# Reordering the router stretch between the last cross-attention and the experts of an encoder step

## The chip, the cores and the metric

One Trainium2 chip, one of its cores. The metric is the device time of one execution in microseconds (us). A profiled execution is recorded instruction by instruction; its span runs from the first to the last instruction. Engines: PE is TensorE, with PEld its weight loads; DVE is VectorE, ACT is ScalarE, POOL is GpSimd, SP is SyncE, which here only issues DMAs.

## The reference, cut

One step of a two-layer encoder over 320 tokens (256 of a prompt, 64 of a running stream), width 1024. Layer 0 ends in a dense SwiGLU, layer 1 in a mixture of 8 experts, two per token:

```
x = x + cross_attn(rms_norm(x, norm_xattn[l]), ...)
h = rms_norm(x, norm_ffn[l])
logits = h @ router                          # 320 x 8
top_v, top_i = top_k(logits, 2)
gates = softmax(top_v)
out = sum over e of gate_full[:, e] * (silu(h @ w1[e]) * (h @ w3[e])) @ w2[e]
x = x + out
```

All of it is float32. Each expert's three weights are 1024 x 2816 or its transpose.

## The kernel before

The activations stand transposed: `xT` holds the residual stream as 8 chunks of 128 features by 320 tokens, `hT` the normed input of a sub-layer in the same form. Tokens form three blocks of 128, 128 and 64. Every engine has its own hand-written list of instructions, and semaphores join them. PSUM has eight banks; `plan` gives each use of a bank a key, such as `("xo", 1, m)` or `"rank"`. `start(key)` waits until the bank's earlier use was freed, `full` waits for a result, `freed` marks a bank as read, and `read` waits for that mark.

**The stretch that changes.** The last projection of the second cross-attention, `("xo", 1, m)` for m = 0 to 7, gives 8 chunks that VectorE adds to `xT` (`residual`). ScalarE scales each new chunk to `hT` (`squares(5)`), and GpSimd sums the squares for the norm. The norm's root is applied late, per token. Between the projections TensorE runs `token_chunk(c)` (from line 1183), two chunks behind: line 1187 adds chunk c's part of the router logits, one bank for each block (5, 6, 7), and line 1193 turns the chunk into token rows, which go to `hnat` in two halves. `keep_clock(n)` (line 1176) runs n matmuls whose result nobody reads; 26 of them stand around the last two chunks.

Then VectorE copies the logits, takes the top two (`MAX8`, `FIND_INDEX8`) and forms `eq` and `chosen`, which mark each token's experts. TensorE counts with `rank` (how many tokens before this one chose the expert, line 1384) and `load` (tokens of each expert, line 1388), then sums the norm (`norm_by_token(5)`) and turns `xT` into token rows, `xnat`, six groups of four turnings. VectorE makes slot numbers of `rank` (`over`, `row`) and from `row` the `onehot`: 1 where a token sits in a slot of expert 0. `gather_first` (from line 1395) multiplies `hnat` by `onehot` on TensorE (line 1408) and so collects expert 0's tokens as `xg`, in two halves, and their roots as `r0` (line 1413). For the other experts, GpSimd scatters `marks` and rows of `hnat` to `slots` in memory and loads one expert's rows ahead (`load_slots`).

**The experts.** `moe_pass` runs 33 parts of 1 MB of weights for each expert. SyncE loads them into a ring of 11 places, and the first part waits for the last use of the projection's weights, `full(sp, LAST_USE["xo1"])`, which is `("xo", 1, 7)`. ScalarE splits each part into a high half (`high`, line 1913), VectorE into a low half (`low`, line 2573), and TensorE multiplies (lines 1439, 1443 and 1457). Before the first part TensorE waits until every bank is free:

```
gather_first()
for b in range(8):
    pe.wait_ge(bank_free[b], uses_of[b])
with pe.Fori(0, E) as i:
    moe_pass(i)
```

`gather_first` of before waits for `read(pe, "rank")`, `read(pe, "load")`, all of `hnat` and three `onehot`. VectorE frees the bank of `load` at line 2581, which stands behind `low(0, 0)` in its list.

Of the kernel before, what the change touches and what calls it, by code (L numbers as in the profile page):

```python
# [36 lines left out]
P = 128  # L37
D = 1024
KC = D // P
# [58 lines left out]
def build(nc, a):  # L98
# [192 lines left out]
    rank = split(take(24), 3)  # L291
# [4 lines left out]
    load = take(8)  # L296
# [45 lines left out]
    def plan_xattn(l):  # L342
        for h in range(XH):
            plan(("xq", l, h), "proj")
            if h == 0:
                plan_norm((1, 4)[l])
        for h in range(XH):
            plan(("xqn", l, h), "misc")

        plan_scores = lambda b: [plan(("xs", l, b, k), "misc") for k in range(2)] if b < 3 else None  # L350
        plan_scores(0)
        plan_scores(1)
        for b in range(3):
# [8 lines left out]
        if l:  # L362
            plan_token_chunk(6)
            plan_token_chunk(7)

    def plan_token_chunk(c):
        if c == 0:
            for b in range(3):
                plan(("logit", b), 5 + b)
        if c % 4 == 0:  # L370
            for b in range(3):
                plan(("hnat", b, c // 4), 2 + b)

# [130 lines left out]
    plan("rank", 5)  # L504
    plan("load", 6)
    plan(("norm", 5), 7)
    XNAT_BANK = [(0, 3), (1, 2), (4, 7)]
    for b in range(3):
        for k in range(2):
            plan(("xnat", b, k), XNAT_BANK[b][k])  # L510
    plan("r0", 7)
# [206 lines left out]
    def _(pool):  # L718
# [120 lines left out]
        sum_squares(4)  # L839
        sum_squares(5)  # L840
# [58 lines left out]
    def _(pe):  # L899
# [220 lines left out]
        def xattn(l):  # L1120
# [44 lines left out]
            for m in range(KC):  # L1165
                project_parts(("xo", l, m), XO[l] + m // 2, m % 2 * P, m, oxT, 4)
                if l and m >= 2:
                    token_chunk(m - 2)
            if l:
                keep_clock(6)  # L1170
                token_chunk(6)
                keep_clock(4)
                token_chunk(7)
                keep_clock(16)

        def keep_clock(n):

            read(pe, ("xo", 1, 6))
            for i in range(n):
                mm(bank[0][:, 0:T], oxT[0][:, i % 4, 0:P], oxT[0][:, i % 4, :], start=True, stop=True)  # L1180

        def token_chunk(c):
            pe.wait_ge(sg("h_ready"), 2 * KC + c + 1)
            for b, (t0, n) in enumerate(BLOCKS):
                key = ("logit", b)
                out = start(key) if c == 0 else bank[use[key][0]]
                ins = mm(out[0:n, 0:E], hT[:, c, t0:t0 + n], routr[:, c], start=c == 0, stop=c == KC - 1)
                if c == KC - 1:
                    end(ins, key)
# [187 lines left out]
        xattn(1)  # L1377
        pe.wait_ge(sg("chosen"), 1)
        out = start("rank")
        for b in range(3):  # L1380
            for bb in range(b + 1):
                lhs = ones if bb < b else const[:, C_UT:C_UT + P]
                rows = BLOCKS[bb][1]
                ins = mm(out[:, b * E:(b + 1) * E], lhs[0:rows], chosen[0:rows, bb], start=bb == 0, stop=bb == b)
        end(ins, "rank")
        out = start("load")
        for b, (t0, n) in enumerate(BLOCKS):
            ins = mm(out[:, 0:E], ones[0:n, :], chosen[0:n, b], start=b == 0, stop=b == 2)
        end(ins, "load")
        norm_by_token(5)  # L1390
        for b, (t0, n) in enumerate(BLOCKS):
            for k in range(2):
                transposes(("xnat", b, k), [(i * P, xT[:, 4 * k + i, t0:t0 + n]) for i in range(4)])

        def gather_first():

            read(pe, "rank")
            read(pe, "load")
            for b in range(3):
                for k in range(2):  # L1400
                    read(pe, ("hnat", b, k))
            pe.wait_ge(sg("onehot"), 3)
            pe.wait_ge(sg("xg_low"), 1)
            for half in range(2):
                for c in range(4):
                    at = (4 * half + c) * P
                    for b, (t0, n) in enumerate(BLOCKS):
                        ins = mm(GA[half][:, c * P:(c + 1) * P], hnat[0:n, b, at:at + P], onehot[0:n, b], start=b == 0, stop=b == 2)  # L1408
                ins.then_inc(sg("turned"), 1)
            pe.wait_ge(sg("root_by_token"), 2)  # L1410
            out = start("r0")
            for b, (t0, n) in enumerate(BLOCKS):
                ins = mm(out[:, 0:1], onehot[0:n, b], rnat[0:n, b:b + 1], start=b == 0, stop=b == 2)
            end(ins, "r0")
# [81 lines left out]
    def _(act):  # L1496
# [24 lines left out]
        def squares(n, tiles=None):  # L1521
# [6 lines left out]
            for c in range(KC):  # L1528
# [8 lines left out]
                if n == 5 and c == 5:  # L1537
                    token_rows(0, 0)

# [18 lines left out]
        def token_rows(b, k):  # L1558
            n = BLOCKS[b][1]
            out = full(act, ("hnat", b, k))  # L1560
            A(hnat[0:n, b, k * 512:(k + 1) * 512], out[0:n], ACT.Copy).then_inc(freed(("hnat", b, k)), 1)

# [351 lines left out]

        norm_root_by_token(5)
        high(0, 0)
        for b, (t0, n) in enumerate(BLOCKS):
            for k in range(2):
                key = ("xnat", b, k)
                out = full(act, key)  # L1920
                A(xnat[0:n, b, k * 512:(k + 1) * 512], out[0:n], ACT.Copy).then_inc(freed(key), 1)
# [55 lines left out]
        gathered_high(0, 0)  # L1977
        gathered_high(0, 1)
        high(0, 2)
# [20 lines left out]
    def _(dve):  # L2000
# [264 lines left out]
        def xattn(l):  # L2265
# [59 lines left out]
            for m in range(KC):  # L2325
                residual(("xo", l, m), m)
# [204 lines left out]
        for b, (t0, n) in enumerate(BLOCKS):  # L2531
            out = full(dve, ("logit", b))
            V.tensor_copy(logit[0:n, b], out[0:n, 0:E]).then_inc(freed(("logit", b)), 1)
        for b in range(3):
            read(dve, ("logit", b))
# [13 lines left out]
        link(V.tensor_copy(rank, split(out[:, 0:3 * E], 3)))  # L2549
# [4 lines left out]
        V.tensor_tensor(rank, rank, base, ALU.add).then_inc(freed("rank"), 1)  # L2554
        link(V.tensor_tensor(over[:, 0], over[:, 0], over[:, 1], ALU.add))
        read(dve, "rank")
# [6 lines left out]
        slot = const[:, C_IOTA:C_IOTA + P]  # L2563
        for b in range(3):
            ins = V.tensor_scalar(onehot[:, b], slot, row[:, 0, b:b + 1], None, ALU.is_equal)
        link(ins)
        for b in range(3):
            V.scalar_tensor_tensor(onehot[:, b], slot, row[:, 1, b:b + 1], onehot[:, b], ALU.is_equal, ALU.add) \
                .then_inc(sg("onehot"), 1)
        def low(i, u):  # L2570

            dve.wait_ge(sg("split_hi"), NP * i + u + 1)
            V.tensor_tensor(part[u % 3][1], RAW[u % DEEP], part[u % 3][0].bitcast(F32), ALU.subtract).then_inc(sg("split_lo"), 1)  # L2573

        link(V.tensor_tensor(gsel[:, 0], top8[:, :, 1], top8[:, :, 0], ALU.subtract))
        dve.wait_ge(sg("root_by_token"), 2)
        V.tensor_tensor(gsel[:, 0], gsel[:, 0], rnat[:, 0:3], ALU.mult).then_inc(sg("gate_pre"), 1)
        low(0, 0)
        out = full(dve, "load")
        link(V.tensor_copy(load, out[:, 0:E]))  # L2580
        V.reduce_max(maxload, load, axis=AX.X).then_inc(freed("load"), 1)
        dve.wait_ge(freed("load"), use["load"][1] + 1)
# [12 lines left out]

        def gathered_low(i, half):
            dve.wait_ge(sg("xg_high"), 2 * i + half + 1)
            c = slice(4 * half, 4 * half + 4)
            V.tensor_tensor(xg[1][:, c], split(GA[half], 4), xg[0][:, c].bitcast(F32), ALU.subtract).then_inc(sg("xg_low"), 1)
# [45 lines left out]
        gathered_low(0, 0)  # L2645
        gathered_low(0, 1)
        out = full(dve, "r0")
        V.tensor_copy(rsel[:, 0:1], out[:, 0:1]).then_inc(freed("r0"), 1)  # L2648
        low(0, 1)
# [45 lines left out]
```

## Time and profile before

| | |
|---|---|
| median of 3 runs | 1594.99 us (1594.74 to 1598.92) |
| the profiled execution | 1594.11 us, its span 1592.4 us |
| busy share: PE, DVE, ACT, POOL | 95%, 67%, 55%, 9% |
| mean granted clock of TensorE | 0.983 |
| memory traffic | 393 MB, mean 247 GB/s |

A busy share is the union of an engine's instructions over the span. The chain of work is followed back from the last instruction: at each step to what released it. A row of a timeline or a chain begins with its start in us from the span's start and its length. The table by stretch gives busy time of each engine and the number of its instructions, the clock that TensorE was granted as a share of full speed, the share of the DMA engines and GB/s.

### The profile page before, as it was taken

What the parts mean: (1) busy time and instruction counts of PE and PEld (TensorE: products, weight loads), DVE (VectorE), ACT (ScalarE), POOL (GpSimd) and SP (SyncE); (2) the same over time, 40 slices, a digit from 0 to 9 for tenths busy, and PEclk for the clock granted to TensorE, in tenths of its full rate; (3) what the DMA queues carried; (4) which work ended last, traced back from release to release, by engine and by line L of the source; (5) the groups of instructions that cost most, each with busy time, mean ns of one, the idle gap of its engine ahead of it and who ended that gap; (6) DMA issues with size and microseconds to landing.
All of it is one profiled execution on the core that took longest, in us unless ns stands there. A gap on an engine that the chain in (4) does not pass through costs nothing.

```text
span 1592.4 us, 22107 instructions
## 1 busy us (share of the span) xinstructions
PE 1517.8 (95%) x7941; PEld 1258.9 (79%) x7941; DVE 1073.4 (67%) x1032; ACT 881.5 (55%) x978; POOL 142.3 (9%) x158
## 2 busy tenths in 40 slices
PE   6999999899999999899999999999999999999995
PEld 5997557699999964578878888888888888888884
DVE  4667323554554416746458988888888888888884
ACT  3454113543343233445457777777777777777773
POOL 2012002120000011101140010100001010010100
PEclk9999999989999999999989999999999999999998
DMA  8432323245553479301099999999999999999991
GB/s 272 163 110 87 132 74 128 60 131 154 139 155 109 145 261 280 113 4 53 22 390 397 387 385 389 382 389 391 384 388 376 388 361 389 387 364 388 361 337 48
DMA packets 240832, 393.13 MB, mean 247 GB/s; under 512 B 11507, under 2 KB 110406, under 8 KB 240742
## 3 DMA queue, kind: packets, MB, share of 16 engines
q1 hardware_dynamic: 234326, 372.59, 65.7%
q0 software_dynamic: 6448, 19.80, 4.3%
q8 instruction: 33, 0.54, 0.1%
q14 instruction: 25, 0.20, 0.0%
HBM read 367.38 MB, written 26.28 MB: 247 GB/s over the span
## 4 chain that ended last, share of the span: by engine, by line
PE 80%; DVE 4%; ACT 3%; issue 2%; DMA 1%; DVEq 0%; POOL 0%; POOLq 0%; ACTq 0%
PE bank L1439 28%; PE bank L1457 14%; PE bank L1213 10%; PE bank L946 5%; PE bank L1234 4%; PE bank L1049 4%; PE bank L1247 3%; PE bank L1443 3%; PE bank L931 2%; PE bank L922 1%; PE bank L1467 1%; ACT part L1913 1%; PE bank L1155 1%; PE bank L1297 1%; PE bank L1408 1%
## 5 line engine op out<-in xcount | busy, mean ns | idle before, releaser
L2573 DVE TENSOR_TENSOR part<-view,part 128x2048 fp32r<-128x2048 f32 x264 | 604.5, 2291 | 87.5 <-ACT part L1913 87.0
L1913 ACT ACTIVATE part<-view 128x2048 fp32r<-128x2048 f32 x264 | 506.5, 1919 | 134.2 <-PE bank L1439 84.9
L1439 PE MATMUL bank<-part,xg 128*128 128x512 f32 x1920 | 452.7, 393 | 1.1 <-DVE view L2648 1.1
L1439 PEld LDWEIGHTS bank<-part,xg 128*128 128x128 f32 x1920 | 359.9, 189 | 75.6 <-issue 1.2
L1457 PE MATMUL bank<-part,hidT 128*128 128x512 f32 x1056 | 248.0, 390 | 6.8 <-DVE hidT L2610 6.8
L1457 PEld LDWEIGHTS bank<-part,hidT 128*128 128x128 f32 x1056 | 197.6, 188 | 49.2 <-DVE part L2573 8.1
L1213 PE MATMUL bank<-hT,ffn_w 128*128 128x320 f32 x1056 | 158.3, 313 | 2.6 <-DVE view L2052 2.6
L1213 PEld LDWEIGHTS bank<-hT,ffn_w 128*128 128x128 f32 x1056 | 157.7, 191 | 3.1 <-DVE view L2052 2.9
L946 PE MATMUL bank<-h,e_tile 128*128 128x320 f32 x576 | 88.6, 314 | 7.1 <-DVE e_tile L2022 3.7
L946 PEld LDWEIGHTS bank<-h,e_tile 128*128 128x128 f32 x576 | 85.7, 190 | 9.8 <-DVE e_tile L2022 4.7
L1234 PE MATMUL bank<-gT,ffn_w 128*128 128x320 f32 x528 | 77.6, 309 | 0.0
L1234 PEld LDWEIGHTS bank<-gT,ffn_w 128*128 128x128 f32 x528 | 77.5, 188 | 0.0
L2258 DVE TENSOR_TENSOR ffn_w<-view,ffn_w 128x2048 fp32r<-128x2048 f32 x22 | 50.4, 2292 | 31.7 <-ACT ffn_w L1760 31.7
L794 POOL TENSOR_TENSOR view<-view 128x320 f32<-128x320 f32 x35 | 34.2, 977 | 410.0 <-ACT view L1536 409.3
L922 PE MATMUL bank<-view,view 128*128 128x128 f32 (+4 forms) x345 | 46.5, 286 | 22.9 <-DMA view<-in_x_sample 9.3
L1247 PE MATMUL bank<-view,view 128*128 128x512 f32 (+1 forms) x144 | 66.3, 599 | 1.2 <-DMA view<-in_attn_w_in 1.2
L922 PEld LDWEIGHTS bank<-view,view 128*128 128x128 f32 (+4 forms) x345 | 38.2, 138 | 36.8 <-issue 10.2
L1760 ACT ACTIVATE ffn_w<-view 128x2048 fp32r<-128x2048 f32 x22 | 42.1, 1913 | 36.7 <-PE bank L1213 36.7
L1943 ACT ACTIVATE hidT<-bank 128x512 fp32r<-128x512 f32 (+1 forms) x48 | 27.1, 564 | 59.5 <-PE bank L1467 59.5
L1049 PE MATMUL bank<-view,view 128*128 128x512 f32 x128 | 58.0, 601 | 1.3 <-DVE view L2175 1.3
L2022 DVE TENSOR_TENSOR e_tile<-view,e_tile 128x1024 fp32r<-128x1024 f32 x24 | 31.1, 1296 | 35.3 <-ACT e_tile L1516 35.3
L863 POOL DMA_DIRECT2D view<-marks x8 | 4.3, 538 | 562.8 <-DVE view L2604 562.8
(303 smaller groups left out, 1598.7 us busy)
## 6 DMA issues: line engine op xcount, KB each, us to landing
view<-in_moe_w SPq DMA_DIRECT2D x528, 512.0 KB, 9.1
view<-in_ffn_w SPq DMA_DIRECT2D x44, 512.0 KB, 5.2
slots<-view SPq DMA_DIRECT2D x5, 2560.0 KB, 21.3
view<-in_even_w_in SPq DMA_DIRECT2D x6, 2048.0 KB, 10.2
view<-in_ffn_w SPq DMA_DIRECT2D x8, 1408.0 KB, 6.2
view<-in_attn_w_in SPq DMA_DIRECT2D x3, 2048.0 KB, 8.0
view<-in_xattn_w_k SPq DMA_DIRECT2D x2, 2048.0 KB, 10.4
view<-in_xattn_w_v SPq DMA_DIRECT2D x2, 2048.0 KB, 8.6
```

The lines of the kernel that those rows point to most:

```text
L922: ins = nc.tensor.transpose(out[0:n, at:at + rows], x, ident[0:rows, 0:rows])
L946: ins = mm(out[:, 0:T], w[j][:, k], rhs, start=k == 0 and n == 0, stop=k == kc - 1 and n == 2)
L1049: ins = mm(out, hT[:, k, c * P:(c + 1) * P], w[:, k], start=k == 0, stop=k == KC - 1)
L1213: ins = mm(bank[2 * s + w][:, 0:T], w_parts[s][y][:, at:at + P], hT_parts[x][:, k], start=k == 0 and n == 0, stop=k == KC - 1 and n == 2)
L1234: ins = mm(bank[4 + 2 * q + t][:, 0:T], w_parts[t][y][:, k * P:(k + 1) * P], gT[x][:, 11 * s + k], start=s == 0 and k == 0 and n == 0, sto ...
L1247: ins = mm(out[0:n, :], hT[:, k, t0:t0 + n], w[:, k], start=k == 0, stop=k == KC - 1)
L1439: ins = mm(H[g][w], xg[x][:, at], part[u % 3][r][:, (2 * c + w) * 512:(2 * c + w + 1) * 512], start=begin and n == 0, stop=done and n == 2)
L1443: ins = mm(bank[7], xg[x][:, at], part[u % 3][r][:, c * 512:(c + 1) * 512], start=begin and n == 0, stop=done and n == 2)
L1457: ins = mm(Y[half], hidT[x][:, 2 * t + c], split(part[u % 3][r], 2)[:, c, half * 512:(half + 1) * 512], start=g == 0 and t == 0 and c == 0 ...
L1913: A(part[u % 3][0], RAW[u % DEEP], ACT.Copy).then_inc(sg("split_hi"), 1)
L2258: V.tensor_tensor(w_parts[s][1], W13[s], w_parts[s][0].bitcast(F32), ALU.subtract).then_inc(sg("w13_low"), 1)
L2573: V.tensor_tensor(part[u % 3][1], RAW[u % DEEP], part[u % 3][0].bitcast(F32), ALU.subtract).then_inc(sg("split_lo"), 1)
```

## The change

- The logits of all three blocks share one bank (5). The 26 `keep_clock` matmuls become 2, on other data, behind the last chunks. Logits of chunks 5, 6 and 7 run ahead of their turnings.
- The six groups of `xnat` are spread (`stream_rows(b, k)`): (0, 0) and (1, 0) behind projections 5 and 6, (2, 0) ahead of the rank, (0, 1) and (1, 1) ahead of the gather, (2, 1) inside it. VectorE copies (1, 0), ScalarE the others.
- `rank` and `load` become one accumulation in one bank: one matmul of all three blocks and three with `ones`, then one copy.
- `onehot` is made from `rank` and `chosen` of expert 0, one operation a block. The third block is used at 128 rows: GpSimd zeroes the unused rows of `hnat`. `gather_first` no longer waits for `load`.
- `r0` moves between the halves of the gather. Slot numbers, counts and marks move behind `low(0, 1)`. ScalarE's exponential of the gates and its table load move behind the gather, `high(0, 1)` between its halves.

```diff
             for m in range(KC):
                 project_parts(("xo", l, m), XO[l] + m // 2, m % 2 * P, m, oxT, 4)
-                if l and m >= 2:
-                    token_chunk(m - 2)
+                if l and 2 <= m < 7:
+                    token_logits(m - 2)
+                    token_rows(m - 2)
+                if l and m in (5, 6):
+                    stream_rows(m - 5, 0)
             if l:
-                keep_clock(6)
-                token_chunk(6)
-                keep_clock(4)
-                token_chunk(7)
-                keep_clock(16)
+                for c in range(5, KC):
+                    token_logits(c)
+                for c in range(5, KC):
+                    token_rows(c)
...
         def keep_clock(n):
-            read(pe, ("xo", 1, 6))
+            read(pe, ("xo", 1, 7))
             for i in range(n):
-                mm(bank[0][:, 0:T], oxT[0][:, i % 4, 0:P], oxT[0][:, i % 4, :], start=True, stop=True)
+                mm(bank[1][:, 0:T], hT[:, 0, 0:P], hT[:, i, :], start=True, stop=True)
+
+        def stream_rows(b, k):
+            t0, n = BLOCKS[b]
+            transposes(("xnat", b, k), [(i * P, xT[:, 4 * k + i, t0:t0 + n]) for i in range(4)])
...
         xattn(1)
+        stream_rows(2, 0)
+        keep_clock(2)
         pe.wait_ge(sg("chosen"), 1)
         out = start("rank")
-        for b in range(3):
-            for bb in range(b + 1):
-                lhs = ones if bb < b else const[:, C_UT:C_UT + P]
-                rows = BLOCKS[bb][1]
-                ins = mm(out[:, b * E:(b + 1) * E], lhs[0:rows], chosen[0:rows, bb], start=bb == 0, stop=bb == b)
+        mm(out[:, 0:3 * E], const[:, C_UT:C_UT + P], chosen.rearrange("p b e -> p (b e)"), start=True, stop=False,
+           skip_group_check=True)
+        for b, (t0, n) in enumerate(BLOCKS):
+            ins = mm(split(out[:, (b + 1) * E:4 * E], 3 - b), ones[0:n], chosen[0:n, b:b + 1].broadcast_to([n, 3 - b, E]),
+                     start=False, stop=b == 2, skip_group_check=True)
         end(ins, "rank")
-        out = start("load")
...
         norm_by_token(5)
-        for b, (t0, n) in enumerate(BLOCKS):
-            for k in range(2):
-                transposes(("xnat", b, k), [(i * P, xT[:, 4 * k + i, t0:t0 + n]) for i in range(4)])
+        stream_rows(0, 1)
+        stream_rows(1, 1)
 
         def gather_first():
-            read(pe, "rank")
-            read(pe, "load")
+            read(pe, "logit")
+            read(pe, ("xnat", 2, 0))
...
+                    for b in range(3):
+                        if half == 0 and c == 0:
+                            pe.wait_ge(sg("onehot"), b + 1)
+                        ins = mm(GA[half][:, c * P:(c + 1) * P], hnat[:, b, at:at + P], onehot[:, b], start=b == 0, stop=b == 2)
+                ins.then_inc(sg("turned"), 1)
+                if half == 0:
...
+                    end(ins, "r0")
+                    stream_rows(2, 1)
```

ScalarE:

```diff
-        norm_root_by_token(5)
         high(0, 0)
-        for b, (t0, n) in enumerate(BLOCKS):
-            for k in range(2):
...
-        act.wait_ge(sg("gate_pre"), 1)
-        A(gsel[:, 1], gsel[:, 0], ACT.Exp).then_inc(sg("gate_exp"), 1)
-        nc.scalar.preload_act_table(ACT.Silu)
-        high(0, 1)
+        stream_rows(2, 0)
+        norm_root_by_token(5)
+        stream_rows(0, 1)
+        stream_rows(1, 1)
...
         gathered_high(0, 0)
+        high(0, 1)
         gathered_high(0, 1)
+        stream_rows(2, 1)
+        act.wait_ge(sg("gate_pre"), 1)
+        A(gsel[:, 1], gsel[:, 0], ACT.Exp).then_inc(sg("gate_exp"), 1)
+        nc.scalar.preload_act_table(ACT.Silu)
         high(0, 2)
```

VectorE, behind `chosen`:

```diff
         out = full(dve, "rank")
-        link(V.tensor_copy(rank, split(out[:, 0:3 * E], 3)))
+        V.tensor_copy(rank_load, out[:, 0:4 * E]).then_inc(freed("rank"), 1)
+        read(dve, "rank")
+        slot = const[:, C_IOTA:C_IOTA + P]
+        for b in range(3):
+            V.tensor_scalar(onehot[:, b], slot, rank[:, b, 0:1], chosen[:, b, 0:1], ALU.is_equal, ALU.mult) \
+                .then_inc(sg("onehot"), 1)
...
+        low(0, 0)
+        link(V.tensor_tensor(gsel[:, 0], top8[:, :, 1], top8[:, :, 0], ALU.subtract))
+        dve.wait_ge(sg("root_by_token"), 2)
+        V.tensor_tensor(gsel[:, 0], gsel[:, 0], rnat[:, 0:3], ALU.mult).then_inc(sg("gate_pre"), 1)
+        gathered_low(0, 0)
+        out = full(dve, "r0")
+        V.tensor_copy(rsel[:, 0:1], out[:, 0:1]).then_inc(freed("r0"), 1)
+        low(0, 1)
```

## Rows read from the trace of the kernel before

**Rows 1.** The page, chain of work: shares of the span by engine.

```profile
PE 80%; DVE 4%; ACT 3%; issue 2%; DMA 1%; DVEq 0%; POOL 0%; POOLq 0%; ACTq 0%
```

**Rows 2.** The chain in order of time, 786 to 920: start, us, what.

```profile
792.36 0.56 PE bank L1187 x6
792.92 0.48 PE bank L1193 x3
...
796.92 2.35 PE bank L1180 x16
799.27 1.33 PE bank L1384 x12
...
801.46 0.74 PE bank L975 x6
...
806.33 1.28 issue
807.61 8.51 PE bank L1408 x48
...
818.06 19.33 PE bank L1439 x72
```

**Rows 3.** The chain, 676 to 700: fp32 matmuls of 320 columns, two calls.

```profile
692.70 1.08 PE bank L1304 x4
```

**Rows 4.** VectorE's timeline, 768 to 850: start, us, line, tiles, idle before.

```profile
796.05 0.59 DVE L2533 COPY view<-bank 128x8 f32<-128x8 f32 x3 [3.16 <-PE bank L1187]
...
800.64 0.18 DVE L2549 COPY view<-bank 128x24 f32<-128x24 f32 x1 [2.29 <-PE bank L1384]
...
802.31 0.67 DVE L2565 TENSOR_SCALAR view<-view,view 128x128 f32<-128x128 f32 x3
...
807.35 0.16 DVE L2581 TENSOR_REDUCE view<-view 128x1 f32<-128x8 f32 x1
...
817.38 0.15 DVE L2648 COPY view<-bank 128x1 f32<-128x1 f32 x1
```

**Rows 5.** ScalarE's timeline, 768 to 850.

```profile
792.92 0.56 ACT L1535 ACTIVATE view<-view,view 128x320 f32<-128x320 f32 x1 [1.86 <-DVE view L2052]
...
803.00 1.91 ACT L1913 ACTIVATE part<-view 128x2048 fp32r<-128x2048 f32 x1
804.82 2.98 ACT L1921 ACTIVATE view<-bank 128x512 f32<-128x512 f32 x6
...
807.91 1.28 ACT L1924 ACT_TABLE_LOAD   x1
809.20 1.91 ACT L1913 ACTIVATE part<-view 128x2048 fp32r<-128x2048 f32 x1
...
816.14 0.60 ACT L1929 ACTIVATE xg<-bank 128x512 fp32r<-128x512 f32 x1 [3.63 <-PE bank L1408]
```

**Rows 6.** The table by stretch: the gather, the MoE's start, the turnings before the gather.

```profile
807.61:816.12 8.51, 8.51 (x49) 6.58 (x49) 1.76 (x12) 4.07 (x5) 4.91 (x5) 1.00 1.06 388
817.00:823.90 6.90, 5.84 (x14) 4.58 (x15) 4.93 (x4) 1.80 (x2) 5.98 (x4) 0.51 1.00 349
...
803.40:806.80 3.40, 2.93 (x15) 2.23 (x13) 2.58 (x5) 3.40 (x6) 0.00 (x0) 0.50 1.05 388
```

**Rows 7.** Line 689 with its landings, 792.3 to 793.25: part 0's two loads.

```profile
L689 SPq DMA_DIRECT2D view<-in_moe_w x2: 367/418/468, 792.4 to 792.8; - x2
...
DMA to landing us min/median/max: 3.8/4.3/4.8
```

**Rows 8.** Line 689 with its landing, 841.1 to 844.5: part 17's second load.

```profile
L689 SPq DMA_DIRECT2D view<-in_moe_w x1: 3577/3577/3577, 841.0 to 841.0; - x1
...
DMA to landing us min/median/max: 14.5/14.5/14.5
```

**Rows 9.** ScalarE's timeline, 860 to 866: the split of part 17.

```profile
862.93 1.92 ACT L1913 ACTIVATE part<-view 128x2048 fp32r<-128x2048 f32 x1 [0.23 <-PE bank L1457]
```

**Rows 10.** GpSimd's timeline, 786 to 915: the load of expert 1's slots.

```profile
840.88 0.54 POOL L857 DMA_DIRECT2D view<-slots x1 [9.92 <-DMA total<-view]
```

More of the change, by code:

```diff
@@ L290, in build @@
     chosen = split(take(24), 3)
-    rank = split(take(24), 3)
+    rank_load = take(32)
+    rank = split(rank_load[:, 0:24], 3)
+    load = rank_load[:, 24:32]
     over = take(48).rearrange("p (k b e) -> p k b e", k=2, b=3)
@@ L295, in build @@
     gsel = take(12).rearrange("p (n b) -> p n b", b=3)
-    load = take(8)
     maxload = take(1)
@@ L372, in plan_token_chunk, with plan_stream_rows @@
                 plan(("hnat", b, c // 4), 2 + b)
+    STREAM_BANK = [(6, 7), (7, 3), (6, 4)]
+    def plan_stream_rows(b, k):
+        plan(("xnat", b, k), STREAM_BANK[b][k])
     for b in range(3):
@@ L503, in build @@
     plan_xattn(1)
[L504 to L508, printed above, removed]
-        for k in range(2):
-            plan(("xnat", b, k), XNAT_BANK[b][k])
-    plan("r0", 7)
+    plan_stream_rows(2, 0)
+    plan("rank", 0)
+    plan(("norm", 5), 1)
+    plan_stream_rows(0, 1)
+    plan_stream_rows(1, 1)
+    plan("r0", 1)
+    plan_stream_rows(2, 1)
     COLS = [512] * 5 + [256]
@@ L839, in _ @@
         sum_squares(4)
+        full(pool, ("xq", 1, 3))
+        pool.memset(hnat[TS:P, 2], 0.0).then_inc(sg("zeros_set"), 1)
+        pool.wait_ge(sg("zeros_set"), 4)
         sum_squares(5)
@@ L1406, in gather_first @@
                     at = (4 * half + c) * P
-                    for b, (t0, n) in enumerate(BLOCKS):
[L1408 to L1414, printed above, removed]
+                    for b in range(3):
[4 more added lines that the diff above has]
+                if half == 0:
+                    pe.wait_ge(sg("root_by_token"), 2)
+                    out = start("r0")
+                    for b, (t0, n) in enumerate(BLOCKS):
+                        ins = mm(out[:, 0:1], onehot[0:n, b], rnat[0:n, b:b + 1], start=b == 0, stop=b == 2)
+                    end(ins, "r0")
+                    stream_rows(2, 1)
         def turn_selected(i):
@@ L1538, in squares @@
                     token_rows(0, 0)
+                if n == 5 and c == 6:
+                    stream_rows(0, 0)
         def norm_root(n):
@@ L1561, in token_rows, with stream_rows @@
             A(hnat[0:n, b, k * 512:(k + 1) * 512], out[0:n], ACT.Copy).then_inc(freed(("hnat", b, k)), 1)
+        def stream_rows(b, k):
+            n = BLOCKS[b][1]
+            key = ("xnat", b, k)
+            out = full(act, key)
+            A(xnat[0:n, b, k * 512:(k + 1) * 512], out[0:n], ACT.Copy).then_inc(freed(key), 1)
         def root(key, out, x):
@@ L1913, in high @@
             A(part[u % 3][0], RAW[u % DEEP], ACT.Copy).then_inc(sg("split_hi"), 1)
+        high(0, 0)
+        stream_rows(2, 0)
         norm_root_by_token(5)
[L1916 to L1921, printed above, removed]
-        act.wait_ge(sg("gate_pre"), 1)
-        A(gsel[:, 1], gsel[:, 0], ACT.Exp).then_inc(sg("gate_exp"), 1)
-        nc.scalar.preload_act_table(ACT.Silu)
-        high(0, 1)
+        stream_rows(0, 1)
+        stream_rows(1, 1)
         def gathered_high(i, half):
@@ L2325, in xattn @@
             for m in range(KC):
+                if l and m == 7:
+                    key = ("xnat", 1, 0)
+                    out = full(dve, key)
+                    V.tensor_copy(xnat[:, 1, 0:512], out).then_inc(freed(key), 1)
                 residual(("xo", l, m), m)
@@ L2529, in _ @@
         xattn(1)
[L2531 to L2535, printed above, removed]
+        out = full(dve, "logit")
+        V.tensor_copy(logit[:, 0:2], split(out[:, 0:2 * E], 2))
+        V.tensor_copy(logit[0:TS, 2], out[0:TS, 2 * E:3 * E]).then_inc(freed("logit"), 1)
+        read(dve, "logit")
         for b, (t0, n) in enumerate(BLOCKS):
@@ L2553, in _ @@
         base = const[:, C_BASE:C_BASE + E].unsqueeze(1).broadcast_to([P, 3, E])
-        V.tensor_tensor(rank, rank, base, ALU.add).then_inc(freed("rank"), 1)
+        V.tensor_tensor(rank, rank, base, ALU.add)
         link(V.tensor_tensor(over[:, 0], over[:, 0], over[:, 1], ALU.add))
-        read(dve, "rank")
         link(V.tensor_tensor(rank, rank, over[:, 0], ALU.add))
@@ L2562, in _ @@
         V.tensor_copy(row_at.bitcast(I32), row).then_inc(sg("rows_ready"), 1)
[L2563 to L2582, printed above, removed]
+        gathered_low(0, 1)
+        link(V.reduce_max(maxload, load, axis=AX.X))
         V.tensor_copy(flag[0:1, 0:1], maxload[0:1, :]).then_inc(sg("flag_ready"), 1)
@@ L2594, in _ @@
         V.tensor_tensor(mark[:, :, 1, 1], gsel[:, 1], gsel[:, 2], ALU.mult).then_inc(sg("mark_ready"), 1)
[L2596 to L2599, printed above, removed]
         def hidden(i, g):
@@ L2643, in moe_last @@
                 after_part(i, u)
[L2645 to L2649, printed above, removed]
         low(0, 2)
```

34 lines of the change are left out of this document (19 added, 15 removed).

## The prediction

> **What bounds the kernel now.** I read the page's chain of work first: TensorE carries 80% of it [rows 1], so the time falls only where TensorE starts something earlier. The change lies in the stretch between the last chunk of the second cross-attention (`("xo", 1, 7)`) and the first MoE matmul, so the next view is that chain in order of time [rows 2]. The reader is to see three things there. First, 16 matmuls of line 1180 (`keep_clock`) run for 2.35 us and end at 799.27, where the first rank matmul starts: work without a result stands on the path. Second, the turnings ahead of the gather (line 922) end at 806.33, and the first gather matmul waits to 807.61. The chain calls this "issue"; the timeline of VectorE names it: the bank of `load` is freed by line 2581, at 807.35 + 0.16 = 807.51 [rows 4]. `gather_first` waits for that bank, and line 2581 is queued on VectorE behind `low(0, 0)`. So the gather waits for the expert counts, which it doesn't use. Third, the gather (line 1408) takes 8.51 us from 807.61, and the MoE starts at 818.06, which is 0.53 us after VectorE's copy of `r0` (817.38 + 0.15).
>
> Two more views show what an earlier start meets. The table by stretch has TensorE at 0.51 of its clock from 817.0 to 823.9, about the lower of its two levels, 1.2 GHz of 2.4 [rows 6]: 5.84 busy us at half speed, some 2.9 us lost. And the loads: part 17 of the first expert was issued at 841.0 and landed 14.5 us later, at 855.5 [rows 8]; ScalarE splits it at 862.93 [rows 9]. These 7.4 us are the smallest lead that I found among the 33 parts of expert 0.
>
> **The change part by part.** Each part is priced in the profiled execution.
>
> *Ahead of the last projection.* Two groups of four turnings (`stream_rows(0, 0)` and `(1, 0)`) now stand before xo 7. Price of a turning of the same form at the full clock: three in 0.48 us (line 1193), 0.16 each [rows 2], so 0.64 a group. xo 7 therefore ends at 792.36 + 1.28 = 793.64 instead of 792.36. SyncE waits for exactly this end before it loads the first expert's weights, so every load starts 1.28 later. The two ACT and DVE copies of these groups fall into their engines' waits for the xo residuals; if that cover failed, each would cost 0.5 to 0.6.
>
> *Logits.* Chunks 5 and 6 (0.56 each [rows 2]) run from 793.64 to 794.76. Chunk 7 needs ScalarE's scaled rows, which ended at 792.92 + 0.56 [rows 5], now 1.28 later, 794.76 too. So the last logits run to 795.35; before, they stood behind ten `keep_clock` matmuls, and the three copies that read them ended at 796.05 + 0.59 = 796.64 [rows 4]. With two copies in place of three I put their end at 795.9, 0.7 earlier. `chosen` was ready by 799.27 at the latest (the rank matmuls started there), so it is ready by 798.5 now.
>
> *To the rank.* Behind the logits stand the turnings of chunks 5 to 7 (3 x 0.48), `stream_rows(2, 0)` (0.64) and two fp32 `keep_clock` matmuls, priced by line 1304, of the same form: four instructions in 1.08 [rows 3]. 795.35 + 1.44 + 0.64 + 1.08 = 798.5. The rank takes 8 instructions instead of 12 in 1.33, so 0.89, and gives the load too (line 1388's six go): 799.4. VectorE copies the result at about 799.45; before at 800.64 [rows 4]. Three compares then make the one-hot (before: three of line 2565 in 0.67, behind ten other operations [rows 4]): all ready by 800.4.
>
> *To the gather.* norm 0.74, two groups of turnings 1.28: TensorE is free at 801.45. Against it stands ScalarE: the first part's second DMA started at 792.8 and landed 4.8 later, 797.6 [rows 7], now 798.9; its split takes 1.91 [rows 5]; the copy of `("xnat", 2, 0)`, which frees the bank that `gather_first` needs, takes about 0.55 (six in 2.98 [rows 5]): 801.35. Both ends meet; the gather starts at 801.45 instead of 807.61, **6.15 earlier**. Queued behind that wait on TensorE is the whole MoE, so each us by which the first part lands later costs one.
>
> *Gather to MoE.* 8.51 for the gather, and inside it now `r0` (0.74, by the six one-column matmuls of line 975 [rows 2]; at most 0.95) and `stream_rows(2, 1)` (0.64): its end is 801.45 + 9.9 = 811.35. Before the MoE all banks must be free, and the last to come free is now that of `("xnat", 2, 1)`: ScalarE's copy stands behind `gathered_high(0, 1)`, 0.02 + 0.60 + 0.50, by line 1929 and the six copies [rows 5]: 812.45. With the 0.53 us of before, the MoE starts at 813.0, **5.05 earlier** than 818.06. Bounds from the unknown prices: 4.6 to 5.6.
>
> *Moved behind the gather, costed at nothing.* `over`, `row`, `maxload` and the marks now stand on VectorE between or behind `low(0, 1)` and `gathered_low(0, 1)`; TensorE needs the second half of `xg` only 5.4 us into the MoE. POOL's marks and scatters start some 5 us later, and the load of the slots with them (before 840.88 [rows 10], then 846); its reader, the turning of the next expert's rows, stands behind parts 30 and over, after 863 in any case [rows 9]. POOL's zeroing of `hnat` stands before its last sum of squares, long ahead of the gather. ScalarE's table load, 1.28 [rows 5], now follows the copy at 812.45: exponential 0.2, table, split of part 2 from 813.95 to 815.85, its low part to 818.2; TensorE wants it at 813.0 + 5.44 = 818.4. This cover is 0.2 us thick.
>
> The row shows the next split starting at 809.20, right where the table load ends (807.91 + 1.28) [rows 5]. The Trainium skill, "ScalarE: Activation LUTs", section "What ACT_TABLE_LOAD costs", counts a drain of about 1.38 us on top; by that TensorE would wait some 1.2 us for part 2, and the gain would be 3.9. No drain is seen in the row, so I go by the row.
>
> **What is late next.** The lead of the loads. All loads come 1.28 later and the parts are used 5.05 earlier, so the 7.4 us shrink to 1.1. They also cap the gain: if the MoE's clock loss of 2.9 shrinks in its turn, only 7.4 - 1.28 = 6.1 us can be won in all before ScalarE waits for part 17. How much of the 2.9 stays isn't known: between nothing and all of it. I take about half a us of the 1.1 that the cap leaves. **Sum: 5.05 + 0.55 = 5.6 us**, between 4.6 and 6.1.
>
> The profiled execution took 1594.11 with its 1592.4 us span, 0.9 below the median of the runs. 1594.11 - 5.6 = 1588.5 for it; against the median, 1594.99 - 5.6 = **1589.4 us**.
>
> **The rivals.**
> 1. *The loads cap it earlier.* If expert 0's parts land some 3 us later than reckoned (the scatter shares the DMA engines and now falls where no lead is left), ScalarE waits for raw parts, and about 3 us of the gain go: 1592.4. For it: 1.1 us of lead is little. Against it: the scatter's bytes are the same, and their delay is already in the 7.4.
> 2. *The gather doesn't start earlier than its other inputs.* If the first part lands late or `high(0, 0)` is late, the bank of `("xnat", 2, 0)` is what the gather waits for; 2.5 us late gives 1592. The change then wins only what the `load` wait cost.
> 3. *Slower: the clock falls before the gather.* The table by stretch shows the granted clock at 0.50, the lower level, from 803.4 to 806.8, behind 3 us of rank, load and norm matmuls of 1 to 8 columns (799.27 to about 802.2) [rows 2, 6]. The new order has 1.6 us of such work, but also 24 fewer `keep_clock` matmuls. If the clock falls there and stays low through the gather, its 8.51 us take up to twice as long: 5.6 gained, 8.5 lost, 1597.9. It decides from the point where the gather loses over 5.6 us. Against it: in the stretch of before the clock was back at 1.00 for the gather, after nothing but turnings [rows 6]. The Trainium skill, "TensorE: Matmul & The Clock Gate", section "Part 1: The HAM clock gate", says that the throttled state is the default and activity lifts it, which speaks for keeping such matmuls. The rows agree that the clock falls behind thin work.
> 4. *More than the cap.* If the clock holds at the MoE's start and the loads come 2 us better than reckoned, all 2.9 come back: 1594.99 - 8 = 1587.
>
> **How the numbers follow.** Forecast 0.56 (1588.6 to 1590.6, the bounds of the sum with the median's spread); loads 0.14; late gather input 0.10; clock before the gather 0.09 (half of it a part of the price, about 1594); better than the cap 0.11. 0.3%, or 4.8 us, is about what a measurement of this kernel can tell from no change: faster than 1590.2 are four fifths of the forecast (0.45), the last case (0.11) and little of the others (0.03): 0.59. Slower than 1599.8 would need the clock's case at its full price and more: 0.04. The rest, 0.37, is the same. The range from 1586.7 to 1594.4 leaves out part of the first tail and the slow end of the clock's case.
>
> **What would show it.** In the changed kernel: rank copy near 799.5; first gather matmul near 801.5; no wait for `load`; MoE start near 813.0, released by ScalarE's copy of `("xnat", 2, 1)`; ScalarE waiting for TensorE, not for DMA, at parts 10 to 20. Wrong it is if the gather starts after 803, if ScalarE waits for raw parts for more than 1 us, or if the clock's row through the gather reads 0.5.

## The result, and the profile after

The changed kernel takes **1585.92 us** (median of 8 runs, 1581.22 to 1588.94) against 1594.76 (8 runs). The ratio is 0.9942, with a 95% interval of 0.993 to 0.9954: 0.58% faster. The medians lie 8.8 us apart, where I forecast 5.6, and the time lies 0.8 us below the low end of the range. The direction and most steps came out, but one price was wrong by 3.1 us.

The chain of work in order of time, changed kernel (start, us, what), answers to [rows 2]. Lines 928 and 1207 turn, 1198 is the logits, 1188 `keep_clock`, 1396 and 1399 the rank, 981 the norm, 1421 the gather, 1427 `r0`, 1584 ScalarE's copy of `("xnat", 2, 1)`, 1454 and 1472 the experts, 1482 their turnings.

```profile
790.78 0.44 PE bank L928 x4
...
796.21 2.06 PE bank L1198 x18
798.27 1.82 PE bank L1207 x9
800.10 0.85 PE bank L928 x4
800.95 1.64 PE bank L1188 x4
802.59 0.14 PE bank L1396 x2
802.73 0.75 PE bank L1399 x6
803.48 0.74 PE bank L981 x6
804.23 1.02 PE bank L928 x8
805.25 2.68 PE bank L1421 x24
807.93 0.65 PE bank L1427 x6
808.58 0.56 PE bank L928 x4
809.13 2.69 PE bank L1421 x24
...
812.35 0.59 ACT view L1584
812.93 0.88 issue
813.82 16.61 PE bank L1454 x72
...
847.22 0.45 PE bank L1482 x4
...
854.09 12.59 DMA view<-in_moe_w
...
871.01 5.78 PE bank L1472 x24
```

Read it from the end of projection 7: 796.21 here, 792.36 before. From there to the first MoE matmul pass 813.82 - 796.21 = 17.6 us; before, 25.7 [rows 2]. The wait for `load` is gone. The gather, 8.51 us before, takes 2.68 + 2.69 = 5.4. The first 72 MoE matmuls take 16.61 where they took 19.33. And there is something new in the middle of expert 0: the chain goes through a DMA.

**Why the profile starts 3.9 us late.** Projection 7 ends 3.85 us later, and the change explains only 2 x 0.44 of it, the two groups of turnings. The rest lies in code that is the same in both kernels. The table by stretch (busy time of the engines, granted clock, DMA share, GB/s) has 655.2 to 672.3 of the changed kernel, in the second row, and then the same stretch of time in the kernel before. The first row, 798.6 to 802.0, is used further down: there the changed kernel turns its last chunks and runs `keep_clock`.

```profile
798.60:802.00 3.40, 3.40 (x15) 2.80 (x14) 1.43 (x13) 2.11 (x4) 0.03 (x1) 0.50 1.06 407
655.20:672.30 17.10, 17.10 (x50) 10.51 (x48) 10.87 (x28) 5.77 (x23) 3.02 (x2) 0.50 0.24 90
```

```profile
655.20:672.30 17.10, 14.70 (x82) 9.58 (x82) 16.13 (x36) 8.30 (x35) 3.03 (x2) 1.00 0.36 124
```

In this execution TensorE ran at half its clock, 1.2 GHz of 2.4, for 17 us of the sliding-window attention, and in that of before at the full one. In the profiles below, projection 7 ends between 790.5 and 796.5 in the five with the order of before, and between 791.2 and 797.7 in the eight with the changed order. So spans of single profiles can't be subtracted (1592.4 - 1586.9 = 5.5 is by chance near my 5.6). I read each stretch from projection 7 on, and the total from the medians.

**The loads.** The lead of a part is the time from its landing to the start of ScalarE's split. Line 692, part 17's second load, then ScalarE's timeline at its split, answer to [rows 8] and [rows 9]; then ScalarE's waits from 846 to 900 (us in total, times, longest):

```profile
L692 SPq DMA_DIRECT2D view<-in_moe_w x1: 4526/4526/4526, 835.5 to 835.5; - x1
...
DMA to landing us min/median/max: 21.9/21.9/21.9
```

```profile
857.46 1.92 ACT L1936 ACTIVATE part<-view 128x2048 fp32r<-128x2048 f32 x1 [1.73 <-DMA view<-in_moe_w]
```

```profile
ACT part L1936 <- DMA view<-in_moe_w: 9.3, 12, 1.7
```

The part landed at 857.4 and was split at once: the lead of 7.4 us is used up. Twelve splits wait for their loads, 9.3 us in all and 1.7 at most.

### The profile page after: what moved, and what is told of

It reads as the page before. It is cut to its first block, busy times and chain, and to the rows that moved or that the text cites. A ratio compares the mean times of both kernels' runs of the same rounds, so it can differ in the third digit from the quotient of the medians.

```text
span 1586.9 us, 22039 instructions
## 1 busy us (share of the span) xinstructions
PE 1513.8 (95%) x7909; PEld 1253.7 (79%) x7909; DVE 1071.9 (68%) x1028; ACT 881.2 (56%) x977; POOL 154.2 (10%) x159
## 4 chain that ended last, share of the span: by engine, by line
PE 80%; DVE 4%; ACT 3%; issue 2%; DMA 2%; SPq 0%; DVEq 0%; POOL 0%; POOLq 0%; ACTq 0%
PE bank L1454 27%; PE bank L1472 14%; PE bank L1227 10%; PE bank L952 5%; PE bank L1248 4%; PE bank L1055 4%; PE bank L1261 3%; PE bank L1458 3%; PE bank L937 2%; PE bank L928 2%; ACT part L1936 1%; PE bank L1482 1%; PE bank L1311 1%; PE bank L1161 1%; DMA view<-in_moe_w 1%
## 6 DMA issues: line engine op xcount, KB each, us to landing
slots<-view SPq DMA_DIRECT2D x5, 2560.0 KB, 21.3
```

## The experiments

In each profile I read the way from the end of projection 7 to the first MoE matmul, the gather, the first 72 MoE matmuls (16.3 us later in the MoE, where the clock is full) and the smallest lead among parts 1 to 32 of expert 0. Part 0, which ScalarE splits ahead of the gather, is left out: its lead was 5.4 us before, and nothing in the changed kernel, x2, x4 and x7. Each ratio is to the runs of before that were taken with it (medians 1594.1 to 1595.0).

| kernel | proj. 7 to MoE | gather, 48 instr. | first 72 | least lead, parts 1 to 32 | median us | ratio to before (95%) |
|---|---|---|---|---|---|---|
| before | 25.7 | 8.51 | 19.33 | 7.4 | 1594.76 | |
| changed | 17.6 | 5.37 | 16.61 | 0.0 | 1585.92 | 0.9942 (0.993 to 0.9954) |
| changed, again | 17.6 | 5.37 | 16.61 | 0.0 | 1585.55 | 0.9938 (0.9924 to 0.9951) |
| x1 | 15.9 | 5.37 | 18.24 | 7.8 | 1584.78 | 0.9921 (0.9895 to 0.9947) |
| x2 | 19.3 | 8.5 | 18.25 | 1.2 | 1586.75 | 0.9948 (0.9928 to 0.9969) |
| x3 | 24.2 | 6.95 | 18.23 | 3.3 | 1589.13 | 0.9958 (0.9944 to 0.9971) |
| x4 (leaves tokens out) | 21.2 | 8.30 | 19.02 | 3.7 | one run, 1591.14 | |
| x5 | 22.9 | 8.27 | 16.60 | 2.3 | 1590.47 | 0.9981 (0.9966 to 0.9996) |
| x6 | 25.7 | 8.51 | 19.39 | 12.7 | one run, 1595.05 | |
| x7 | 19.6 | 6.96 | 16.63 | 0.3 | 1589.31 | 0.9958 (0.9945 to 0.9972) |
| x8 | 17.3 | 7.03 | 16.64 | 7.3 | 1583.67 | 0.9933 (0.992 to 0.9946) |
| x9 | 13.8 | 5.37 | in two pieces | 5.2 | 1580.53 | 0.9906 (0.9883 to 0.9929) |
| x10 | 21.6 | 5.37 | 16.63 | 1.1 | 1587.48 | 0.9953 (0.9936 to 0.997) |

**Why is the gather faster? x2, x3 and x4.** x2 undoes the padding in the changed kernel:

```diff
-                    for b in range(3):
+                    for b, (t0, n) in enumerate(BLOCKS):
...
-                        ins = mm(GA[half][:, c * P:(c + 1) * P], hnat[:, b, at:at + P], onehot[:, b], start=b == 0, stop=b == 2)
+                        ins = mm(GA[half][:, c * P:(c + 1) * P], hnat[0:n, b, at:at + P], onehot[0:n, b], start=b == 0, stop=b == 2)
```

> The changed kernel with the third block of the gather at its 64 rows again. Theory (the gather is faster because all its matmuls have 128 rows): its 48 instructions take 8.5 us again in place of 5.4, the MoE starts 3.1 us later against xo 7, the lead of the loads grows by as much, so the 1.45 us of waits for raw parts vanish, and the time is 1.6 to 2 us above the changed kernel, about 1587.6. Rival (it is faster because it is cut in two by r0, or because of the clock): 5.4 us as before and about 1585.9.

x3 makes the same edit the other way round in the kernel before, with the zeroing of `hnat`:

```diff
         sum_squares(4)
+        full(pool, ("xq", 1, 3))
+        pool.memset(hnat[TS:P, 2], 0.0).then_inc(sg("zeros_set"), 1)
+        pool.wait_ge(sg("zeros_set"), 4)
         sum_squares(5)
...
-                        ins = mm(GA[half][:, c * P:(c + 1) * P], hnat[0:n, b, at:at + P], onehot[0:n, b], start=b == 0, stop=b == 2)
+                        ins = mm(GA[half][:, c * P:(c + 1) * P], hnat[:, b, at:at + P], onehot[:, b], start=b == 0, stop=b == 2)
```

> The kernel before with the padded third block alone (unused rows of hnat zeroed, gather at 128 rows). Theory (padding): gather 5.4 us in place of 8.5, MoE start 3.1 us earlier, smallest lead of the loads 7.4 - 3.1 = 4.3 us, so nothing is given back; time 1594.8 - 3.1 = 1591.7. Rival (the gather's speed comes from elsewhere): 8.5 us and 1594.8.

x4 takes all three blocks at 64 rows in the changed kernel, and so leaves out half the tokens of the two full blocks:

```diff
-hnat[:, b, at:at + P], onehot[:, b], start=b == 0
+hnat[0:64, b, at:at + P], onehot[0:64, b], start=b == 0
```

> The changed kernel with all three blocks of expert 0's gather at 64 rows; the other half of the tokens of the two full blocks is left out of expert 0, so its output differs. What of the padding pays: theory A (a change of the number of rows between matmuls costs, as a weight load of the other height waits for the running matmul): all the same height, so 48 instructions in 5.4 us, no idle weight loader. Theory B (matmuls of 64 rows are themselves slow): 8.5 us or more.

In x2 the gather takes 8.5 us again. The groups of the gather by form (line, engine, operation, tile, rows x columns, count | busy us, mean ns of one | idle us before them) show where. First the weight loader in the kernel before, then in the changed one, then in x2:

```profile
L1408 PEld LDWEIGHTS bank<-view,view 128*128 128x128 f32 x32 | 4.2, 190 | 2.6 <-issue 1.7
L1408 PEld LDWEIGHTS bank<-view,view 64*128 64x128 f32 x16 | 2.4, 184 | 1.0
```

```profile
L1421 PEld LDWEIGHTS bank<-view,view 128*128 128x128 f32 x48 | 5.5, 192 | 0.0
```

```profile
L1421 PEld LDWEIGHTS bank<-view,view 128*128 128x128 f32 x32 | 4.2, 190 | 1.2 <-issue 0.5
...
L1421 PEld LDWEIGHTS bank<-view,view 64*128 64x128 f32 x16 | 2.4, 184 | 1.0
```

With one height the weight loader never idles; with 128, 128 and 64 rows in turn it idles 0.12 us before each load of the other height (1.0 us over 8 such changes, and as much on the way back), and two starts at each change come 0.20 to 0.21 us after the one before instead of 0.112. x4 tells height from change. Its first half of the gather, at the full clock, from the chain:

```profile
803.56 2.87 PE bank L1421 x24
```

The 24 instructions of 64 rows take 2.87 us, the first of them after a change; the rest start 0.112 apart, as those of 128 rows. So 64 rows cost nothing by themselves, and the change of height costs: theory A, within its half at the full clock. The 5.4 us that it gave for all 48 didn't come, as the second half ran at half clock and took 5.43, most starts 0.213 apart. In x3 the clock was low for the first 13 instructions (0.213 apart), and the rest start 0.112 apart; x10, below, has the whole gather in 5.37 in the kernel before's order. On the times, x2 is 0.8 us above the changed kernel, where I had expected 1.6 to 2; the intervals overlap, so the times alone wouldn't show it. x3 gained more than the 3.1 us: by its interval 4.6 to 8.9 (its profile is of a run of 1595.36).

**What the wait for `load` was worth, and both together: x5 and x10.** x5 moves VectorE's reading of the counts, in the kernel before:

```diff
+        out = full(dve, "load")
+        link(V.tensor_copy(load, out[:, 0:E]))
+        V.reduce_max(maxload, load, axis=AX.X).then_inc(freed("load"), 1)
+        dve.wait_ge(freed("load"), use["load"][1] + 1)
         low(0, 0)
-        out = full(dve, "load")
...
```

> The kernel before with one edit: VectorE reads the expert counts (load) ahead of low(0, 0) in place of behind it. Theory (the gather waited 1.3 us for the bank of load alone): the gather starts right behind the turnings, about 1.2 us earlier against xo 7, the MoE too, loads still in the lead: 1594.9 - 1.2 = 1593.7. Rival (another input is as late, such as the one-hot or the norm's root): the wait stays within 0.3 us of 1.3 and the time is 1594.9.

The chain of x5 (line 922 turns, 1408 gathers, 1439 and 1457 are the experts):

```profile
802.94 2.77 PE bank L922 x24
805.71 8.27 PE bank L1408 x48
...
815.95 16.60 PE bank L1439 x72
...
849.35 0.44 PE bank L1467 x4
...
872.08 5.44 PE bank L1457 x24
```

The gather starts right behind the turnings: 1.28 us of "issue" are gone [rows 2]. The turnings take 2.77 where they took 4.13, since the clock stayed full, and projection 7 to MoE shrank by 2.85 in this profile. A full clock at the turnings wouldn't have shortened it without the edit. The chain of x3, which keeps the wait (line 925 turns):

```profile
806.30 2.77 PE bank L925 x24
809.07 2.65 issue
```

There the turnings take 2.77 too, and the wait grows to 2.65. In all three profiles that keep it (before, x3, x6) the gather starts 15.25 us behind projection 7, while the turnings take 4.13, 2.77 and 4.05. Without it the gather starts 12.6 us behind projection 7 in x5, and 14.3 in x10, whose turnings ran at the low clock (4.44). So the wait was worth 1.0 to 2.6 us, as the clock falls. The median fell 3.8 us, where I had expected 1.2; the ratio gives 0.6 to 5.4.

x10 has both, the edits of x3 and x5:

> The kernel before with two edits: the padded third block of the gather, and the counts (load) read ahead of low(0, 0). Theory (these two make most of the change's gain, 3.1 + 1.2 us, and the rest is the shorter way to the rank and the moved turnings): xo 7 to MoE about 21.3 us (25.7 before, less 3.1 and 1.3), no wait for raw parts in expert 0, time 1594.5 - 4.4 = about 1590. Rival (they hide each other, as the gather is then bound by another input): xo 7 to MoE above 22.3 us and 1591.5 or more.

```profile
804.77 5.37 PE bank L1412 x48
```

21.6 us from projection 7 to MoE, as expected (21.3): the two don't hide each other. The median is 1587.48, below the 1590 that I expected, so by the medians these two small edits make most of the change's gain. The least lead is 1.1 us, and no split waits for a load.

**Are the loads the bound? x1, x6 and the second profile.** x1 starts the loads of expert 0 when VectorE has split the last tile of the projection's weights, in the changed kernel:

```diff
-        full(sp, LAST_USE["xo1"])
+        sp.wait_ge(sg("tile_low"), len(TILES))
         load_expert(0, 0, first=True)
```

> The changed kernel with one edit: SyncE starts the first expert's loads when VectorE has split the last projection tile, not when TensorE has used it. Theory (in the changed kernel the lead of the loads is used up, ScalarE waits for raw parts from about part 17 to 30 of expert 0, and TensorE loses about 1.45 us by it): the first load starts 8 to 10 us earlier against xo 7, every part's lead is over 5 us, ScalarE waits for no DMA in expert 0, and the time falls by 1.4 to 2 us against the changed kernel, to about 1584.3. Rival (the waits come from the scatter's share of the DMA engines, whatever the lead): the waits of 1.4 us stay and the time is that of the changed kernel, about 1585.9.

```profile
793.85 2.06 PE bank L1198 x18
...
801.22 2.68 PE bank L1421 x24
...
809.75 18.24 PE bank L1454 x72
```

The loads start 9.5 us ahead of projection 7's end instead of at it. The least lead is 7.8, no split waits for a load, and the gather starts 7.4 us behind projection 7 instead of 9.0 (1.6 us of this is the clock, which was full here at the rank). So the waits came from the lead. The median is 1.1 us lower than the changed kernel's, where I had expected 1.4 to 2, with intervals that overlap.

x6 is the same edit in the kernel before:

> The kernel before with the early loads of x1. Theory (there the smallest lead is 7.4 us, so nothing waits for a load): lead over 12 us, no wait for raw parts before or after, xo 7 to MoE 25.7 us less what the clock at the turnings takes, time 1594.5. Rival (loads beside the projection disturb it, or some wait was a load): xo 7 to MoE changes by over 1 us with the clock alike.

The lead grows to 12.7 us and 25.7 us stay 25.7: there no load was late.

> The changed kernel once more, for a second profile: its first profile had the clock at half speed from 798.6 to 802.0, at the rank matmuls. Theory: from xo 7 to MoE 16.2 to 17.6 us, depending on where the clock is low; ScalarE waits for raw parts in the middle of expert 0 in either case, longer where the clock was full; median about 1586.

The second profile of the changed kernel repeats the first: 17.6 us, half clock at the rank, waits for loads, 1585.55.

**What the two `keep_clock` matmuls do: x7 and x8.** x7 leaves them out of the changed kernel, x8 also has the early loads:

```diff
         stream_rows(2, 0)
-        keep_clock(2)
         pe.wait_ge(sg("chosen"), 1)
```

> The changed kernel without its last two keep_clock matmuls. Theory (the lead of the loads caps the changed kernel): the rank matmuls start 0.7 us earlier against xo 7 where the clock is full, but the gather waits for the first raw part and its split, and what is left of the gain is given back by waits for raw parts, so the time stays within 0.5 us of 1585.9. Rival A (TensorE's own order is the bound): 0.8 to 1 us less. Rival B (these two matmuls hold the clock): the granted clock falls to half ahead of the gather and its 5.4 us double, 2 to 5 us more.

> The changed kernel with the early loads of x1 and without the two keep_clock matmuls. Theory (with the loads early the stretch is bound by TensorE and chosen): the rank matmuls wait for chosen, 0.6 to 0.8 us earlier than in x1, and all of it reaches the end: xo 7 to MoE 15.2 us, no wait for raw parts, time 0.7 us below x1, about 1584. Rival (clock): TensorE falls to half speed ahead of the gather, 16 us or more from xo 7 to MoE and the time 2 us or more above x1.

The table by stretch of x7, then its gather in the chain:

```profile
800.10:810.30 10.20, 10.20 (x50) 9.90 (x49) 4.90 (x20) 5.82 (x11) 0.02 (x1) 0.50 1.05 392
```

```profile
807.14 4.27 PE bank L1420 x24
...
812.62 2.69 PE bank L1420 x24
```

TensorE ran at half clock for 10.2 us, through the rank, the turnings and most of the first half of the gather: rival B of x7. The median is 3.4 us above the changed kernel's, though the intervals touch. In x8 the clock fell too, for 3.4 us, and the first half of the gather took 4.34; its median, 1583.67, is still not above x1's. In its profile the way to the MoE is 1.4 us longer than in x1, and the first 72 MoE matmuls are 1.6 shorter. So without these two matmuls the clock was low in the first half of the gather in both profiles; in the four profiles that keep them with the padded gather in this order (changed, again, x1, x9) both halves ran at the full clock. x4, which keeps them too, had a low clock in its second half. What that costs in the time isn't settled: 3.4 us in one pair and nothing in the other.

**A faster version: x9.** Behind the gather TensorE waits 2.0 us, for ScalarE's copy at 812.35 and the 0.88 after it. x9 has the early loads and takes that copy ahead:

```diff
         high(0, 1)
-        gathered_high(0, 1)
         stream_rows(2, 1)
+        gathered_high(0, 1)
```

> The changed kernel with the early loads of x1 and ScalarE's copy of the last turning, (xnat, 2, 1), ahead of gathered_high(0, 1) in place of behind it. Theory (behind the gather TensorE waits 2.0 us for that copy and for nothing else): the copy ends before the gather does, so the MoE starts 0.6 us behind the gather's end, 1.4 us earlier against xo 7 than in x1 (14.5 us where the clock is full), and with the loads early all of it stays: 1584.8 - 1.4 = 1583.4. Rival (the MoE's first parts wait for VectorE, whose order has the slot numbers before the second half's low part): TensorE waits at its third part instead, and the time is that of x1.

TensorE's timeline of x9:

```profile
802.33 2.84 PE L1421 MATMUL bank<-view,view 128*128 128x128 f32 x24
805.06 5.75 PE L1454 MATMUL bank<-part,xg 128*128 128x512 f32 x24
811.57 11.22 PE L1454 MATMUL bank<-part,xg 128*128 128x512 f32 x48 [0.77 <-DVE part L2584]
```

The MoE follows the gather without a gap, 13.8 us behind projection 7. The rival came true in part: the third part waits 0.77 us for VectorE. **1580.53 us**, ratio 0.9906 (0.9883 to 0.9929), is the lowest time of the study, below both kernels. Its interval overlaps that of x1, so the copy's own share is shown by the trace and not by the times.

## Why the prediction was wrong

**Right: what bounded it.** The wait for `load` was real; it took 1.28 us in the profile of before, and 1.0 to 2.6 were to be won there (x5, x10). The gather does start on TensorE's own order, ScalarE's copy of `("xnat", 2, 1)` does release the MoE, and the order of the steps held.

**Right within a few tenths: projection 7 to the rank.** The groups of turnings took 0.44, not 0.64. The logits' copies ended 2.3 us behind projection 7, as reckoned. The rank took 0.14 + 0.75 = 0.89, to the digit. Rank start: 4.86 us behind projection 7 by the sum, 4.7 in x1 at the full clock; in the profile of the changed kernel 6.4, since the clock fell at 798.6: `keep_clock` took 1.64 for 1.08, and the turnings ahead of it were slower too. The gather's start, 7.8 by the sum, was 7.4 in x1 and 9.0 in the changed kernel's profile. Behind the gather 2.0 us passed to the MoE, 1.65 by the sum.

**Wrong: "8.51 for the gather".** This is the step that failed. I carried the price of before over to a gather that I had described as changed, with the third block "at 128 rows", and costed the padding at nothing. It took 5.37, 3.1 us less. The cause, shown by x2 and x4, is the change of height between matmuls. The kernel before showed it: the groups by form have its weight loader idle before loads of both heights. I had read that line without the form. From the starts in that trace, two at each change are about 0.1 us late, so 16 changes x 0.2 us would have given the 3.1. The Trainium skill, "TensorEngine Tiling (Array Packing)", section "Tiling Modes", lists modes of 128 rows and of 64 rows, and says that a change of the tiling mode drains TensorE. The 0.12 us of idle weight loader at each change would fit that; no run here shows in which mode the matmuls ran. I hadn't weighed this rule.

**Wrong in size: the clock at the MoE's start.** I took 0.55 of the 2.9 us that the half clock cost there [rows 6]. The first 72 matmuls took 16.61 instead of 19.33, so 2.7 came back. It isn't always so: they took 18.2 in x1 and x3. With the unpadded gather they took 19.33, 19.39, 18.25 and 16.60, with the padded one 16.6 five times and 18.2 twice. Whether the padded gather ahead of the MoE has a part in that, these few profiles don't show; it would explain why x3 and x10 gained more than their stretch shows. How much of the 2.9 comes back in one execution is luck, as far as these runs go.

**Right in kind, wrong in size: the cap of the loads.** I expected the lead of 7.4 us to be the limit, at 6.1 us of gain. (It wasn't the smallest among the 33 parts: part 0 had 5.4. That one is used ahead of the gather and cost TensorE nothing here.) The limit is there: the lead at part 17 is zero in both profiles of the changed kernel, and that ScalarE waited over 1 us for raw parts was one of my signs of being wrong. What it took can be read from the chains. From the turn at 847.22 to line 1472 at 871.01 pass 23.79 us; the same way in x5, 849.35 to 872.08, is 22.73. With the 0.34 by which that group of line 1472 is longer, and 0.06 in the next, this is 1.45 us. So the gain came to 8.1 - 0.9 + 2.7 - 1.45 = 8.5 us (projection 7 to MoE, projection 7 later, clock, loads), and the measured 8.8 agrees. The cap stood 2.4 us higher than I put it. The loads of expert 0 began 0.9 later in place of 1.28, and part 17 landed 61.2 us behind the first load's start instead of 63.2 (855.5 - 792.4). Why 2 us less isn't settled. Part 17's second load was issued 39.3 us behind the first load's start instead of 48.6; the scatter spread longer (below); and GpSimd's load of the slots, 0.5 MB, was issued ahead of part 17's landing before (840.88 [rows 10]) and behind it in the changed kernel:

```profile
858.84 0.53 POOL L863 DMA_DIRECT2D view<-slots  x1 [9.69 <-DMA total<-view]
```

I had put it at 846; TensorE didn't wait for it.

**The rivals.** The fourth, "more than the cap" (1587, chance 0.11), is nearest to what happened, though not by its reasons alone. The first (loads cap it earlier) has its mechanism and the wrong size. The third, half clock ahead of the gather, appeared in x7 and x8, and cost the gather 1.6 and 1.7 us (6.96 and 7.03 for 5.37) where I allowed 8.5: the clock was back before the first half ended. ScalarE's table load took its 1.28 with nothing behind it:

```profile
813.03 1.28 ACT L2000 ACT_TABLE_LOAD   x1
814.33 1.92 ACT L1936 ACTIVATE part<-view 128x2048 fp32r<-128x2048 f32 x1
```

TensorE had part 2 in time. The drain of 1.38 us that the Trainium skill ("ScalarE: Activation LUTs", section "What ACT_TABLE_LOAD costs") adds isn't seen: the next split starts 0.02 us behind the load.

## What to carry to other kernels

Don't carry a duration over to an operation whose shape changes with the edit: split the row by form first, and look at the weight loader's idle time, since a chain of small matmuls can lose much to the changes of height (here 3.1 us on top of 5.4). A block padded with zeros can then make the whole chain faster. A wait that ends at a fixed time swallows what is won ahead of it, so remove the wait first. When a consumer starts earlier, write down its smallest lead over its loads and start the loads earlier in the same edit: here this, and one copy moved ahead of a conversion, were worth another 5 us by the medians.

## What the runs showed that I had not expected

GpSimd's issue of an indirect DMA takes longer while VectorE splits weights. GpSimd's timeline before, where VectorE is idle for the first row and splits from 817.45 to 821.9, and from 825.59 to 827.9:

```profile
815.08 0.91 POOL L846 DMA_INDIRECT marks<-view,view  x1 [0.30 <-issue]
...
817.51 3.06 POOL L853 DMA_INDIRECT slots<-view,view  x1 [0.31 <-issue]
...
825.60 0.90 POOL L853 DMA_INDIRECT slots<-view,view  x1 [0.30 <-issue]
```

In the changed kernel the marks fall into the MoE, where VectorE's splits (2.29 us each) follow one another:

```profile
816.83 2.67 POOL L852 DMA_INDIRECT marks<-view,view  x1 [18.20 <-DVE view L2624]
819.81 2.22 POOL L852 DMA_INDIRECT marks<-view,view  x1 [0.30 <-issue]
```

The six marks take 2.2 to 2.7 us each there, and 0.91 to 1.07 before; each ends 0.8 to 0.9 us behind the end of a split. The last row of before is an exception: it began with a split and took 0.90. I didn't vary this by itself. The Trainium skill, "SBUF — State Buffer", section "SBUF: two separate sides", says that VectorE with two operands in SBUF and a GpSimd operation that reads SBUF take turns on one pair of ports, each for a whole instruction. The rows agree for GpSimd, but for the exception; VectorE's splits stay at 2.3 us, so none is seen to wait. That this delay spread the scatter out, and so left the loads more room at part 17 than I had reckoned, is argued from these rows and not shown.
